# Converting 26 of 40 weight blocks on GpSimd during the early pipeline stages of a hybrid encoder layer

**Profiler page.** The page is one execution under the profiler, slowest core; times in us unless marked ns, Lnnn a source line. Parts: engine busy times, 40 slices in busy tenths (PEclk is TensorE's granted clock), DMA queues, the critical chain, the costliest instruction groups (busy, mean ns, idle before and its releaser), DMA issues.

```text
span 2881.0 us, 45746 instructions; the slowest of 8 cores (2833.3 to 2881.0 us)
## 1 busy us (share of the span) xinstructions
PE 1916.9 (67%) x13006; PEld 1107.8 (38%) x13006; DVE 952.1 (33%) x2327; ACT 924.8 (32%) x2132; POOL 279.2 (10%) x382
## 2 busy tenths in 40 slices
PE   0001002699877877787778878877887788788776
PEld 0000001466434643454345434543544354445433
DVE  0000001222542354235423532353245334522552
ACT  0111002313531453245224522462345134423532
POOL 1120000000011001100110011002000200020011
PEclk9999999799889888998888889998998999899889
DMA  8995445345115312522252225222521352244113
GB/s 226 247 276 161 52 56 173 117 144 173 50 61 199 110 58 72 199 91 73 76 176 95 73 72 192 88 68 94 198 79 56 104 191 74 67 149 159 64 56 139
DMA packets 176678, 346.43 MB, mean 120 GB/s; under 512 B 22547, under 2 KB 106131, under 8 KB 176403
## 3 DMA queue, kind: packets, MB, share of 16 engines
q1 hardware_dynamic: 154132, 267.21, 30.3%
q0 software_dynamic: 22304, 76.30, 7.5%
HBM read 295.62 MB, written 47.71 MB: 119 GB/s over the span
## 4 chain that ended last, share of the span: by engine, by line
PE 48%; SPq 12%; DMA 11%; DVE 9%; issue 8%; ACT 8%; POOL 2%; another core or an unknown queue 1%; DVEq 1%; ACTq 0%; POOLq 0%
SPq L149 12%; PE p_pj L674 10%; PE p_o L577 7%; PE p_o L674 6%; DMA s_wbuf<-wb_scr 4%; PE p_o L458 3%; PE p_o L474 3%; PE p_st L674 2%; DVE s_Em L632 2%; DMA out<-s_BT 2%; PE p_o L764 2%; PE p_pj L574 2%; DVE s_hT L497 2%; ACT s_xs L439 2%; ACT s_s L587 2%
## 5 line engine op out<-in xcount | busy, mean ns | idle before, releaser
L632 DVE TENSOR_TENSOR s_Em<-s_E,s_mk 128x256 bf16<-128x256 bf16 (+2 forms) x1408 | 363.5, 279 | 98.0 <-PE p_o L577 60.8
L674 PE MATMUL p_pj<-s_hT,s_wbuf 128*128 128x512 bf16 x1344 | 357.9, 429 | 0.1
L577 PE MATMUL p_o<-s_Em,s_va 128*65 128x128 bf16 x2048 | 255.4, 237 | 130.4 <-DVE s_Em L632 123.8
L577 PEld LDWEIGHTS p_o<-s_Em,s_va 128*65 128x65 bf16 x2048 | 153.2, 119 | 223.5 <-issue 158.0
L622 ACT ACTIVATE s_E<-p_pj 128x256 bf16<-128x256 f32 x640 | 200.1, 391 | 60.2 <-DVE s_Em L632 38.3
L674 PEld LDWEIGHTS p_pj<-s_hT,s_wbuf 128*128 128x128 bf16 x1344 | 143.0, 108 | 193.3 <-issue 73.5
L622 ACT ACTIVATE s_E<-p_st 128x256 bf16<-128x256 f32 x640 | 197.5, 396 | 25.3 <-DVE s_Em L632 16.5
L674 PE MATMUL p_o<-s_hT,s_wbuf 128*128 128x512 bf16 x640 | 176.5, 425 | 0.0
L317 PE MATMUL p_pj<-s_onehot,rb_aug 33*24 33x512 f32 x4 | 3.6, 1047 | 259.1 <-DMA wpool_f<-w_pool 259.1
L458 PE MATMUL p_o<-s_hT,s_wbuf 128*128 128x512 bf16 x592 | 146.8, 407 | 29.5 <-DVE s_hT L497 29.5
L492 PE MATMUL p_o<-s_ident,s_xs 128*128 128x128 bf16 x112 | 11.7, 239 | 232.5 <-ACT s_xs L439 232.5
(11 more groups left out here) (156 smaller groups left out, 2635.4 us busy)
## 6 DMA issues: line engine op xcount, KB each, us to landing
s_wbuf<-wb_scr SPq DMA_DIRECT2D x354, 512.0 KB, 3.7
stg<-w_in SPq DMA_DIRECT2D x64, 512.0 KB, 11.5
s_xb<-x SPq DMA_DIRECT2D x48, 512.0 KB, 6.9
s_mk<-mk_scr POOLq DMA_DIRECT2D x66, 320.0 KB, 3.3
wb_scr<-cvt POOLq DMA_DIRECT2D x40, 512.0 KB, 8.6
s_sgs<-x POOLq DMA_DIRECT2D x16, 512.0 KB, 5.0
s_BT<-x POOLq DMA_DIRECT2D x16, 512.0 KB, 6.3
out<-s_sgs POOLq DMA_DIRECT2D x16, 512.0 KB, 3.6
```

The costliest lines, as they stand in the source:

```text
L577: rec["pv"].append((lambda em, r4=r4, ks=ks, g=g, st_=first_o12, o12=o12, h=h: nc.tensor.matmul(o12[0:65, 128 * r4:128 * r4 + 128], lhsT=v ...
L632: P.op(DVE, lambda o_ap=o_ap, i_ap=i_ap, m_ap=m_ap: nc.vector.tensor_tensor(out=o_ap, in0=i_ap, in1=m_ap, op=ALU.mult), reads=[E0hb[k][hf_ ...
L674: P.op(PE, lambda dc=dc: nc.tensor.matmul(bank[:, 0:T], lhsT=wbk[:, dc, 128 * seg:128 * seg + 128], rhs=hT[:, s, dc, :], start=(dc == 0), ...
```

**Timings so far.**

| what | value |
|---|---|
| measured runs | 2873.55 and 2975.05 us, median 2924.3 us |
| profiled execution | 2882.78 us, span of its slowest core 2881.0 us |
| busy share, PE / DVE / ACT / POOL | 67% / 33% / 32% / 10% |
| DMA share, 0 to 100, 100 to 200, 200 to 300 us | 0.87, 0.94, 0.63 |
| DMA share, 300 to 420 us | 0.39 to 0.43 |
| DMA share, 480 to 540, 540 to 600, 600 to 700 us | 0.34, 0.30, 0.49 |
| TensorE busy, 0 to 200, 480 to 600, 600 to 700 us | 0, 82.9, 95.4 us |

**Task.**

```python
h = _rmsnorm(x, norm_gain[l])
z = h @ w_in[l]                                   # 1024 x 8192
a_in, a_gate, q, k, v, b_gp, g_logits = jnp.split(z, splits, axis=-1)
y_a = (_multiscale_pool(a_in, w_pool[l], pool_scale[l]) * jax.nn.silu(a_gate)) @ w_proj_a[l]
shp = (B, S, N_ATT_GROUPS, HEADS_PER_GROUP, HEAD_DIM)      # 3 groups of 8 heads of 64
att = _dilated_attention(q.reshape(shp), k.reshape(shp), v.reshape(shp), rel_bias)
y_b = (att * jax.nn.silu(b_gp)) @ w_proj_b[l]
gates = jax.nn.sigmoid(g_logits.reshape(B, S, 2, D) + b_gate[l])
merged = gates[:, :, 0] * y_a + gates[:, :, 1] * y_b
x = x + merged @ w_out[l]
return _rmsnorm(x, final_gain)
```

**Modification.** The first 14 blocks in use (keys, values and the pooling input) are converted as before. The other 26 (queries, gates, output projections) are converted by a new function, `bg_convert`, all on GpSimd: it issues the load, casts, and issues the store, with `merged` as its one staging buffer and `AT` as its one bf16 buffer, both unused until the first `stageB`. Its calls stand between the early stages. `load_block` now waits for the block's store, and a small copy in `kv_stage` moves from GpSimd to VectorE.

```diff
+    PART1 = [BLK[f"{kv}{g}{hb}"] for g in (2, 0, 1) for kv in ("K", "V") for hb in (0, 1)] + [BLK["AI0"], BLK["AI1"]]
+    PART2 = ([BLK[f"Q{ab}{pr}"] for pr in range(4) for ab in ("A", "B")] + [BLK["AG0"], BLK["AG1"]]
+             + [BLK[f"{nm}{q}"] for q in range(4) for nm in ("PAB", "GA", "GB")] + [BLK[f"WO{q}"] for q in range(4)])
+    wblkb = [Buf() for _ in range(NBLK)]
...
-        for bi, segs in enumerate(_blocks):
-            k = bi % NST
+        for n1, bi in enumerate(PART1):
+            segs = _blocks[bi]
+            k = n1 % NST
...
-            E = cv_engs[bi % 3]
+            E = cv_engs[n1 % 3]
...
-        P.dma(SP, wbuf[i][:, :, :].rearrange("p a b -> p (a b)"), wb_d.ap()[BLK[name]], wb_sem[i], writes=[wbufb[i]])
+        P.dma(SP, wbuf[i][:, :, :].rearrange("p a b -> p (a b)"), wb_d.ap()[BLK[name]], wb_sem[i],
+              reads=[wblkb[BLK[name]]], writes=[wbufb[i]])
         return wbuf[i], wbufb[i]
+
+    bg = {"n": 0}
+    stg2 = merged[:, :, :].rearrange("p a b -> p (a b)").bitcast(F32)
+    cvt2 = AT[:, :, :].rearrange("p a b -> p (a b)")
+    ld2_sem = P.sem("bgld")
+    st2_sem = P.sem("bgst")
+
+    def bg_convert(count):
+        for _ in range(count):
+            if bg["n"] >= len(PART2):
+                return
+            bi = PART2[bg["n"]]
+            bg["n"] += 1
+            segs = _blocks[bi]
+            s3 = stg2.rearrange("p (a b) -> p a b", b=256)
+            if segs[0][0] == "win":
+                for si, (_, c0) in enumerate(segs):
+                    srcap = win_d.ap()[:, c0:c0 + 128].rearrange("(kc p) c -> p kc c", p=128)
+                    P.dma(POOL, s3[:, :, si * 128:(si + 1) * 128], srcap, ld2_sem, writes=mergedb if si == 0 else [])
...
+            for mb_ in mergedb:
+                mb_.w = (ld2_sem, ld2_sem.val)
+            P.op(POOL, lambda: nc.gpsimd.tensor_copy(out=cvt2, in_=stg2), reads=mergedb, writes=ATb)
+            P.dma(POOL, wb_d.ap()[bi], cvt2, st2_sem, reads=ATb, writes=[wblkb[bi]])
...
-        P.op(POOL, lambda: nc.gpsimd.tensor_copy(out=va[g][:, ks, :, :, 64],
-                                                 in_=valid[:, c:c + 1].unsqueeze(2).to_broadcast([128, 4, 8])),
+        P.op(DVE, lambda: nc.vector.tensor_copy(out=va[g][:, ks, :, :, 64],
+                                                in_=valid[:, c:c + 1].unsqueeze(2).to_broadcast([128, 4, 8])),
...
+    bg_convert(2)
     stageA1a(0); stageA1b(0)
+    bg_convert(4)
     stageA1a(1); stageA1b(1)
+    bg_convert(4)
     stageA1a(2); stageA1b(2)
+    bg_convert(4)
     stageA1a(3); stageA1b(3)
+    bg_convert(4)
     for g in (0, 1):
         kv_stage(1, g)
+        bg_convert(2)
         kv_stage(2, g)
+        bg_convert(2)
     u_tiles([7, 8])
+    bg_convert(len(PART2))
     for i in range(MAIN0, MAIN1):
```

More of the change, by code:

```diff
@@ L223, in next_st @@
         return st4[i]
+    PART1 = [BLK[f"{kv}{g}{hb}"] for g in (2, 0, 1) for kv in ("K", "V") for hb in (0, 1)] + [BLK["AI0"], BLK["AI1"]]
+    PART2 = ([BLK[f"Q{ab}{pr}"] for pr in range(4) for ab in ("A", "B")] + [BLK["AG0"], BLK["AG1"]]
+             + [BLK[f"{nm}{q}"] for q in range(4) for nm in ("PAB", "GA", "GB")] + [BLK[f"WO{q}"] for q in range(4)])
+    assert sorted(PART1 + PART2) == list(range(NBLK))
+    wblkb = [Buf() for _ in range(NBLK)]
     with ExitStack() as es0:
@@ L410, in load_block @@
         wstate["n"] += 1
-        P.dma(SP, wbuf[i][:, :, :].rearrange("p a b -> p (a b)"), wb_d.ap()[BLK[name]], wb_sem[i], writes=[wbufb[i]])
+        P.dma(SP, wbuf[i][:, :, :].rearrange("p a b -> p (a b)"), wb_d.ap()[BLK[name]], wb_sem[i],
+              reads=[wblkb[BLK[name]]], writes=[wbufb[i]])
         return wbuf[i], wbufb[i]
+    bg = {"n": 0}
[15 more added lines that the diff above has]
+                    P.dma(POOL, s3[:, :, si * 128:(si + 1) * 128], srcap, ld2_sem, writes=mergedb if si == 0 else [])
+            elif segs[0][0] == "pab":
+                c0 = segs[0][1]
+                P.dma(POOL, s3[:, 0:4, :], wpa_d.ap()[:, c0:c0 + 256].rearrange("(kc p) c -> p kc c", p=128), ld2_sem, writes=mergedb)
+                P.dma(POOL, s3[:, 4:8, :], wpb_d.ap()[:, c0:c0 + 256].rearrange("(kc p) c -> p kc c", p=128), ld2_sem, writes=[])
+            else:
+                c0 = segs[0][1]
+                P.dma(POOL, s3[:, :, :], wout_d.ap()[:, c0:c0 + 256].rearrange("(kc p) c -> p kc c", p=128), ld2_sem, writes=mergedb)
+            for mb_ in mergedb:
+                mb_.w = (ld2_sem, ld2_sem.val)
+            P.op(POOL, lambda: nc.gpsimd.tensor_copy(out=cvt2, in_=stg2), reads=mergedb, writes=ATb)
+            P.dma(POOL, wb_d.ap()[bi], cvt2, st2_sem, reads=ATb, writes=[wblkb[bi]])
     def hslot(c):
```

**After the run.** Faster: a run takes 2.1% less time than it did.

| | before | after |
|---|---|---|
| time against the kernel before, 95% interval | 1 | 0.9792 (0.974 to 0.9844) |
| core 0, last store of the conversion landed | 238.2 us | 88.0 us |
| core 0, set-up done | 449.9 us | 295.5 us |
| core 0, first multiply by an attention mask | 711.9 us | 646.7 us |
| core 0, span | 2860.1 us | 2785.1 us |

The kernel is 2.1% faster (1.6 to 2.6%), about 60 us. All times of before in this part are of its core 0 as well.

What follows compares the result with a forecast made beforehand. The stretch before attention was taken as the bound: 153 us saved on conversion, less 58 us because GpSimd's 26-block chain ends after the early stages, leaves 95 us. Forecast 2785 us, 8 times in 10 between 2715 and 2875 us.

Steps and rivals of the forecast that it cites:

- early stages: Norm, transpose and key/value projections of four input chunks before attention: 254 us as before, from 305 us, attention possible at 559 us.
- set-up: Setting up the constants, between conversion and input chunks: has nothing to do with the blocks and keeps its 213 us.
- The step for the conversion: Weight conversion at the kernel's front, bound by transfers: 14 blocks at 6.1 us plus 6 drain, 92 us; 153 us saved.
- The step for one background block: GpSimd chain through one staging buffer before the mask loads: about 12 us a block, 26 blocks 312 us, 305 to 617 us.
- The wait, forecast at 58 us: Before attention: GpSimd's chain ends at 617 us, 58 us later than the early stages would be done.
- The way to the other side: Background loads sharing DMA engines land in 12 us or more: 16 us a block, chain 416 us, about 2890 us, no gain.

**Why the prediction was right.**

**The time and the luck in it.** The forecast was 2785 us, a gain of 95 us, with a range of 2715 to 2875 us. The kernel took 2818 us, a gain of 2.1% or about 60 us: inside the range, and under two thirds of the gain. Core 0 took 2785.1 us in the profiled execution, but that this is the forecast to the microsecond is luck. The sum was made from core 5, the slowest before at 2881.0 us; core 0 took 2860.1 us before and gained 75 us, not 95. Whether the gain is over 2% or within it, to which the forecast gave 0.70 and 0.22, the interval of 1.6 to 2.6% leaves open.

**The main cause.** The conversion of 26 blocks left the front of the kernel, so the early stages began 154 us sooner (295.5 instead of 449.9 us on core 0). More than half of it was given back before attention: 66 us in one wait and 23 us in slower early stages, so that the first mask multiply came 65 us sooner (646.7 instead of 711.9 us). The wait is that of the GpSimd queue: the first mask load stands behind all 26 blocks, which were one chain of 346 us through a single staging buffer. With a second staging buffer and all blocks converted the wait was gone, and core 0 took 2724.8 us (the kernel 0.9516 of the time before); with the last 8 blocks left out it was gone as well, and core 0 took 2724.8 us (0.9466). With only the first two mask loads moved ahead of the blocks, the wait moved to the next transfer on that queue (67.2 us on core 1). So the mechanism of the forecast is right: conversion taken from the front, and attention held back by the chain on GpSimd's queue.

**The step for the conversion.** 14 blocks at 6.1 us and 6 us of drain were to end at 92 us, 153 us earlier; on core 0 they ended at 88.0 us, 150 us earlier. The set-up kept its length (207 against 212 us).

**The step for one background block.** This is the term that was too small, and it is most of what is missing from the gain. The forecast was 12 us: issues 1.6 (0.8 us each, which no row gave), landing 8 (near the 8.7 us of a load that SyncE issued at 1.07 us in the kernel before), cast 1.9, store issue 0.5. Measured on core 0: 13.3 us, made of issues 1.6 (0.89 us for each load of 1,024 rows), 8.6 us of waiting for the load, cast 1.9, the handover from cast to store 0.57, which the forecast had left out, and store issue 0.57. Over 26 blocks that is 346 instead of 312 us. The mean hides two speeds: the first 18 blocks, beside the early stages, took (550.2 - 296.0) / 18 = 14.1 us each, and the last five, in the wait, (642.1 - 590.9) / 5 = 10.3 us, four of them loaded by one transfer instead of two. The mask loads were forecast for 617 us and went out at 642.1 us: 34 us for the longer chain, less 9 us since the set-up ended at 295.5 and not at 305 us, 8 of which are only the difference between cores 0 and 5 before the change. From the set-up's end to the first multiply, 89 us were given back on core 0 instead of the 58 us of the forecast.

The Trainium skill, "DMA: Bandwidth & Descriptors", section "Anatomy of one DMA — SWDGE (gpsimd) path", puts one transfer issued by GpSimd at about 2.0 us plus its bytes over 436e3 per us; for 1,048,576 bytes that is an estimate of 4.4 us. Here one such transfer, a block of `w_out` in rows of 1 KB, issued at 601.49 us while TensorE of core 0 stood still, was cast at 608.62 us, 7.1 us later, with the other cores loading too; the measurement is well above the estimate.

**What the sum left out: the early stages get slower.** They were taken to last as long as before; they took 285 instead of 262 us from the end of the set-up to the operands of the first multiply. With all background blocks left out they took 262.7 us, so the blocks slow them, and by way of the shared DMA engines: the DMA share was 0.80 instead of 0.45, the weight blocks landed in 5.7 us instead of 3.3, and 20.6 of the 23 us are longer waits of ScalarE for the input and of TensorE for one weight block. On the end this cost little, because the chain and not the early stages ended last: with a chain of the same length, faster early stages would only have waited longer. The wait, forecast at 58 us, was 65.8 us, and that this is so near is partly luck: a chain 34 us longer makes it longer, and the slower early stages take 23 us of that away again.

The Trainium skill, "DMA: Bandwidth & Descriptors", section "Queues, rings and completion order", says that each DMA engine goes round between the queues that have work for it. The later landing of weights from SyncE's queue (5.7 instead of 3.3 us), while GpSimd's queue has transfers in flight, fits that; no row shows the order of the packets.

**Core by core.** The forecast was one sum, and the cores differ. On cores 0 to 3, whose granted clocks were alike (0.88 to 0.89), the chain took 346, 343, 366 and 361 us, the mask loads went out at 642.1, 645.1, 673.7 and 656.1 us, and the spans were 2785.1, 2791.9, 2820.4 and 2801.8 us: each core ended 2143 to 2147 us after its mask loads. So the end of the chain sets the end of each core, and the kernel's time is that of the core with the latest chain. With the chain off the path (8 blocks left out) the eight spans lie between 2711.6 and 2731.5 us.

**The way to the other side** was a chain of 16 us a block, with loads that land in 12 us or more under full DMA load, and no gain. It did not come: beside the early stages a block took 14.1 us, at a DMA share of 0.80 and a median landing of 8.2 us. With a second staging buffer the share was 0.94 and the loads of `w_in` did take 9.3 to 14.3 us in the median, but two blocks were under way at once and a block took 10.6 us. So the single buffer's waiting in turn made the chain too long, and the sharing of the DMA engines added to it.

**What stays open.** From the first mask multiply to the end core 0 took 2148 us before, 2138 us after, 2138 and 2136 us with 8 blocks left out and with two buffers, and 2153 us with all 26 left out. The 10 us between before and after are why core 0 gained 75 us when its attention began 65 us sooner; no run tells their cause. The eight cores of one execution differ by 13 to 34 us in this part, and the means over the cores are 2146 us before, and 2145, 2140 and 2151 us in the three runs, so whether an earlier start is given back there is not shown. Counted from the set-up's end to the end of the kernel, the means are 2410 us before, 2424 us with eight blocks left out, 2429 us with two buffers and 2417 us with all left out: once the wait is gone, the slower early stages cost some 7 to 12 us.

**What to carry to other kernels.**

Work that is moved behind other work is free only if the queue that carries it is empty again when the next stage needs that queue: multiply the number of pieces by the length of one chain (issue, landing, cast, handover, store) and compare it with the time there is, and look at what stands behind it in the same engine's order. If the chain is too long while the DMA engines are not full (0.80 here), a second staging buffer is the remedy to try first: it took a block from 13.3 to 10.6 us and the wait from 66 us to none. Moving only the first transfer that waits ahead of the queue moved the wait to the second.

**What the runs showed of the hardware.**

In the changed kernel an issue on GpSimd of a load of 1,024 rows of 512 bytes took 0.89 us against 0.57 us for a store of 128 rows, half a megabyte each: eight times the rows cost over half as much again. In the wait TensorE's granted clock fell to 0.50, its lower level of 1.2 GHz. It was at 0.50 still in the first 5 us with work, at 0.81 in the next and at full speed after them, as the stretches of core 0 after the change show (columns as above):

```profile
640.00:645.00 5.00, 0.00 (x0) 0.00 (x0) 0.00 (x0) 0.00 (x0) 2.65 (x4) 0.50 0.41 129
645.00:650.00 5.00, 2.45 (x19) 1.68 (x20) 2.50 (x12) 1.80 (x6) 0.00 (x0) 0.50 0.28 107
650.00:655.00 5.00, 4.72 (x56) 3.11 (x56) 3.85 (x15) 4.42 (x15) 0.00 (x0) 0.81 0.02 7
655.00:660.00 5.00, 4.63 (x62) 2.89 (x60) 3.97 (x15) 4.09 (x15) 0.00 (x0) 1.00 0.00 0
```
